# Summing the last squares of the RMS norm with TensorE instead of VectorE

### What is the reference?

```python
def _rmsnorm(x, g):
    xf = x.astype(jnp.float32)
    y = xf * lax.rsqrt(jnp.mean(xf * xf, axis=-1, keepdims=True) + RMS_EPS)
    return y.astype(x.dtype) * g
# per layer
#   h = _rmsnorm(x, norm_attn[l]);  x = x + mixers(h, w_in[l], ..., w_out[l])
#   h = _rmsnorm(x, norm_mlp[l]);   x = x + _mlp(h, w_up[l], w_down[l])
# at the end: y = _rmsnorm(x, norm_final)
```

### Which lines change?

The last step, q = 3, is no longer added by VectorE. `norm_sums` waits for three additions instead of four, sums `xsum` (steps 0 to 2) over its partitions as before, and then adds to the same columns of PSUM the partition sums of the two squares of step 3, read straight from slot 1 of `xsq`. It waits for each of these squares when it comes to it. So TensorE does 18 one-column products at each norm where it did 6, and VectorE two additions of 128x576 less.

```diff
-        sq, sq_pair, sq_add = ev("squares", 8), ev("squares_paired", 3), ev("squares_added", 4)
+        sq, sq_pair, sq_add = ev("squares", 8), ev("squares_paired", 2), ev("squares_added", 3)
...
             def norm_sums(r, odd, B):
 
                 ones, S = const["all_ones"][:], B[:, 400:400 + NT]
-                pe.wait_ge(sq_add.sem, sq_add.at(r, 4))
+                pe.wait_ge(sq_add.sem, sq_add.at(r, 3))
                 pe.sem_inc(waits_taken_pe, 1)
-                for t in range(NT):
-                    for rows in (slice(0, P),) if t < 4 else (low, high):
-                        last = mm(S[rows, t:t + 1], xsum[odd][:, t * P:t * P + ROWS[t]], ones[:, 0:1],
-                                  start=(t == 0), stop=True, skip_group_check=True)
+                for e in range(3):
+                    if e:
+                        pe.wait_ge(sq.sem, sq.at(r, 6 + e))
+                        pe.sem_inc(waits_taken_pe, 1)
+                    squares = xsum[odd] if e == 0 else xsq[odd][:, 1, e - 1, :]
+                    for t in range(NT):
+                        for rows in (slice(0, P),) if t < 4 else (low, high):
+                            last = mm(S[rows, t:t + 1], squares[:, t * P:t * P + ROWS[t]], ones[:, 0:1],
+                                      start=(e == 0 and t == 0), stop=(e == 2), skip_group_check=True)
                 last.then_inc(n_sum.sem, 1)
...
             def add_squares(r, q, odd):
 
+                if q == 3:
+                    return
                 dve.wait_ge(sq.sem, sq.at(r, 2 * q + 2))
...
-            for q in range(4):
+            for q in range(3):
                 add_squares(0, q, 0)
...
-                    if u == U_UP:
-                        add_squares(l * 2 + 1, 3, 1)
...
-                add_squares(l * 2 + 2, 3, 0)
```

### Where does the old version spend its time?

One profiled execution on the slowest core, in us unless ns is written; L12 is line 12 of the kernel. 1 busy time (PEld: TensorE's weight loads), 2 busy tenths in 40 slices (PEclk: granted clock), 3 DMA queues, 4 the chain that ended last, 5 costly groups with the idle time before them and its releaser, 6 DMA issues.

```text
span 2328.2 us, 43538 instructions
## 1 busy us (share of the span) xinstructions
PE 2238.4 (96%) x13592; PEld 1599.4 (69%) x13592; DVE 897.8 (39%) x2384; ACT 566.9 (24%) x1356; POOL 646.7 (28%) x719
## 2 busy tenths in 40 slices
PE   7999999999999999999999999999999899999998
PEld 4545567676766777777745455777676677777776
DVE  2013754343344222336510157434344522233374
ACT  2102651111123412220211046311111233221202
POOL 0002760101043443444100047410102424343340
PEclk9999999999999999999999999999999999999999
DMA  9633017888864444454375410388878545444441
GB/s 355 247 140 96 1 55 272 310 287 297 295 253 155 183 168 169 174 204 181 116 271 199 150 48 0 141 305 284 307 283 292 224 152 185 171 185 169 168 169 41
DMA packets 128818, 448.19 MB, mean 193 GB/s; under 512 B 17953, under 2 KB 89890, under 8 KB 107554
## 3 DMA queue, kind: packets, MB, share of 16 engines
q1 hardware_dynamic: 118768, 416.45, 48.8%
q10 hardware_dynamic: 9906, 29.98, 3.7%
HBM read 435.76 MB, written 152.57 MB: 253 GB/s over the span
## 4 chain that ended last, share of the span: by engine, by line
PE 89%; DVE 4%; issue 4%; POOL 1%; ACT 1%; DMA 1%; DVEq 0%; SPq 0%; POOLq 0%; ACTq 0%
PE bank L1062 39%; PE bank L1145 14%; PE bank L1358 10%; PE bank L1426 3%; PE bank L1534 3%; PE bank L1293 2%; PE bank L1325 2%; PE bank L1305 2%; PE bank L1158 1%; PE bank L1480 1%; PE bank L1559 1%; POOL zone L919 1%; PE bank L1506 1%; PE bank L1536 1%; PE bank L1543 1%
## 5 line engine op out<-in xcount | busy, mean ns | idle before, releaser
L1062 PE MATMUL bank<-zone,ring 128*128 128x288 f32 x1664 | 424.8, 407 | 9.0 <-DVE zone L1697 6.4
L1062 PEld LDWEIGHTS bank<-zone,ring 128*128 128x128 f32 x1664 | 314.8, 190 | 102.0 <-DVE zone L1697 11.8
L1062 PE MATMUL bank<-zone,w 128*128 128x288 f32 x1408 | 353.5, 406 | 0.0
L1145 PE MATMUL bank<-ring,hT 128*128 128x512 f32 (+2 forms) x800 | 330.1, 566 | 6.5 <-ACTq L749 5.0
L1062 PEld LDWEIGHTS bank<-zone,w 128*128 128x128 f32 x1408 | 267.5, 190 | 73.9
L1145 PEld LDWEIGHTS bank<-ring,hT 128*128 128x128 f32 (+1 forms) x800 | 147.5, 189 | 158.2 <-issue 147.1
L873 POOL TENSOR_TENSOR w<-ring 128x512 f32<-128x512 f32 x72 | 95.5, 1327 | 544.3 <-PE bank L1062 309.4
L1358 PE MATMUL bank<-ring,w 128*128 128x128 f32 x2048 | 242.5, 277 | 0.0
L1358 PEld LDWEIGHTS bank<-ring,w 128*128 128x128 f32 x2048 | 233.0, 192 | 4.0 <-issue 3.8
L611 ACT COPY zone<-bank 128x288 f32<-128x288 f32 x72 | 28.7, 398 | 559.8 <-PE bank L1062 559.8
L986 POOL TENSOR_TENSOR zone<-constants,stat 128x1024 f32<-128x1024 f32 x16 | 30.3, 1896 | 455.2 <-DVE stat L2056 455.2
(11 more groups left out here) (256 smaller groups left out, 2768.9 us busy)
## 6 DMA issues: line engine op xcount, KB each, us to landing
out_dil_s<-in_state_kv_dil SPq DMA_DIRECT2D x48, 2720.0 KB, 12.1
ring<-in_w_units SPq DMA_DIRECT2D x72, 1024.0 KB, 4.8
zone<-in_dilated_v SPq DMA_DIRECT2D x16, 3072.0 KB, 12.3
ring<-in_cache_kv_cmp SPq DMA_DIRECT2D x256, 128.0 KB, 2.2
ring<-in_cache_kv_sel SPq DMA_DIRECT2D x256, 128.0 KB, 6.3
ring<-in_w_in SPq DMA_DIRECT2D x10, 2048.0 KB, 8.1
zone<-in_dilated_k SPq DMA_DIRECT2D x16, 1280.0 KB, 5.8
zone<-in_dilated_k SPq DMA_DIRECT2D x16, 1024.0 KB, 7.9
```

The lines of the kernel that those rows point to most:

```text
L1062: last = mm(dst[:, 0:HALF], lhs[:, k, :], rhs(k), start=first and k == 0, stop=(k == 3), skip_group_check=True)
L1145: last = mm(dst, hT[:, k, t * P:t * P + ROWS[t]], ring[:, n % 2, k * CH:k * CH + width], start=start and k == 0, stop=stop and k == KT - 1)
```

### How fast was the old version?

| | |
|---|---|
| time, median of 3 (lowest to highest) | 2330.11 us (2325.73 to 2333.2) |
| the profiled execution | 2330.11 us, span 2328.2 us, mean granted TensorE clock 0.994 |
| TensorE (PE) busy | 2238.4 us, 96% of the span, 13592 matmul records |
| VectorE (DVE) busy | 897.8 us, 39% |
| ScalarE (ACT) busy | 566.9 us, 24% |
| GpSimd (POOL) busy | 646.7 us, 28% |
| chain that ended last | PE 89%, DVE 4%, issue 4% |
| the one-column products of `norm_sums` (L1043) | 60 records in all, 12 at each norm, 167 to 353 ns each |
| the adds of L1654 and L1657 | 15 each, 0.75 and 0.76 us each |

### What was predicted before the run?

The prediction took TensorE (PE) to bound the kernel, busy 96% of the span. It summed +8.7 us at the inner norms and -1.0 us at the final norm to +7.7 us, 2337.8 us from 2330.1; it predicted 2337.5 us, range 2332.5 to 2342.

### Faster or slower?

New time over old: 1.0068, so slower.

The changed kernel took 2346.10 us (median of 4, 2341.94 to 2347.63) against 2330.09 us before: 1.0068 times the time, 95% interval 1.0052 to 1.0085, so 16 us slower. The forecast was 2337.5 us with a range of 2332.5 to 2342 (its sum gave 7.7 us slower).

What follows compares the result with a forecast made beforehand.

Steps and rivals of the forecast that it cites:

- TensorE bounds the kernel at the inner norms, and nothing is saved there by taking adds off VectorE: At the four inner norms: squares' sum ready microseconds before TensorE came, which runs without a gap, so nothing is saved.
- Two more passes cost 2.2 us at each inner norm, 8.7 us together: At the four inner norms: a pass takes 1.09 us at full clock, two more 2.2 us, all on the path, +8.7 us.
- At the final norm TensorE is released earlier, ahead of the fall of the clock, and 1.0 us is saved: At the final norm: the third add releases TensorE; three passes at 1.09 us end at about 2315.0, not 2316.0, saving 1.0 us.
- The last transposes run at half clock again: Behind the final norm's sums: after a gap of about 2.7 us, half clock expected as before (24 matmuls in 5.26 us).
- Three passes at half clock at the final norm would bring 2341 us, near the upper end of the range: Slower case at the final norm: three passes at half clock take 6.5 us and bring 2341 us; no separate chance given.

### Why was the prediction wrong?

The main cause of the measured 16 us is in two parts: about half is TensorE's time for the 96 one-column records added at the four norms inside the layers, and about half is TensorE's clock, which falls from 1.00 to 0.50 during or just behind the 36 one-column records in a row and stays down for 3 to 7 us, over the weight products that follow. The forecast (2337.5 us, range 2332.5 to 2342) had the first half and not the second. With the same passes put apart between weight products the changed kernel took 2338.6 us, not 2346.1; the kernel before with 24 one-column records added at each inner norm, and nothing else changed, took 2348.1 us, and with wide records of the same duration 2339.3 us.

- *TensorE bounds the kernel at the inner norms, and nothing is saved there by taking adds off VectorE.* Right. The ten adds that went (VectorE's busy time fell by 6.5 us) were awaited by nobody at these norms.
- *Two more passes cost 2.2 us at each inner norm, 8.7 us together.* Right as the price of the records: with the clock kept up, the kernels with passes apart and with wide records were 8.2 and 9.0 us over the kernel before. Wrong as the price of the change, and this is the step that failed. The 1.09 us were read from a pass of twelve records at a clock of 1.00, and were carried over to three passes in a row as if the clock did not depend on what TensorE executes. In the profiled execution the sixteen weight records behind the first norm took 9.61 us in place of 7.13. Over the four norms the clock cost 12.3 us there. In the timed executions it cost less, 7.5 us by the medians with passes together and apart; their mean granted clocks were 0.990 to 0.993, against 0.988 in the profiled one.
- *At the final norm TensorE is released earlier, ahead of the fall of the clock, and 1.0 us is saved.* The release was right (the gap shrank from 2.78 to 0.65 us), the saving was not: the clock fell within the longer row of one-column records, the sum took 4.35 us and not 3.3, and ended 6.96 us after the start of the transposes in place of 6.90. The forecast reckoned the clock only with the idle gap, and held it at full speed for three passes. Nor was the old pass at half clock a fixed price: three profiled executions with the old final norm took 19.11, 19.02 and 17.64 us from the first transposes to the end, and two with the new one 19.15 and 18.06. Differences between executions of the same code are larger than the 1.0 us that was forecast, so a saving or a loss of that size cannot be read from them. Which of the row, the 0.65 us gap and the transposes ahead of it brings the clock down there, no run separates.
- *The last transposes run at half clock again.* Right in the profiled execution: 24 records in 5.34 us at a granted clock of 0.50, 5.26 us before. It is not so in every execution: with the passes apart at the inner norms, and this norm unchanged, they took 4.43 us, the last 1.1 us at a granted clock of 1.00.
- *Three passes at half clock at the final norm would bring 2341 us, near the upper end of the range.* The clock was seen as a risk, but only where TensorE had been idle. At the inner norms, where it is never idle, the risk was not priced; in the profiled execution the norm with 24 more records took 5.6 us longer at three of the four, 3.5 us of it for the clock, and 4.1 us longer at the third, 1.9 us of it for the clock; that takes the time past the range.

The Trainium skill, "TensorE: Matmul & The Clock Gate", section "What's actually happening", says that a hardware monitor sets the clock by how busy TensorE has lately been. This trace agrees only if "busy" is not read as the busy share of the profile, which was 1.00 us in each microsecond while the clock fell. The same page, in its box on the warm-up in that section, says that the clock's switching differs from execution to execution of one kernel; the runs agree: over five executions of the kernel with 24 one-column records added, the mean granted clock went from 0.989 to 0.994 and the time from 2351.5 to 2342.4 us.

What stays open: what it is in a row of one-column records that lets the clock fall. The wide records that did not do it differ from them in three ways, in the number of moving columns, in the number of weight loads (10 for 24) and in the operand (squares for ones), and no run takes these one by one. Nor was a row between 12 and 36 records tried. Of the 22.4 us by which the profiled execution was longer than that of the kernel before, the stretches between the norms hold 2.4 us; 1.6 us of them are 40 attention records that ran mostly at half clock behind a wait, in 3.77 us in place of 2.17, with code that the change does not touch.

### What carries over to other kernels?

A row of small products on a saturated TensorE has two prices: its own time, and what it does to the clock of the dense products behind it. Read the granted clock stretch by stretch behind such a row, as no wait and no idle time shows the second price; the sign of it here was untouched products that took twice their time (4.21 us in place of 2.10). If the small products must be done, put them apart between dense ones, which here gave back 7.5 of 16 us; and on an engine that is the bottleneck anyway, adding to TensorE to spare an engine at 39% was a loss of 8 us even so.

### What did the runs show of the hardware that was not expected?

- TensorE's granted clock fell from 1.00 to 0.50 while its busy share was 1.00 us in each microsecond, during 36 one-column float32 records in a row or up to 1.2 us behind them, and came back 3 to 7 us later, among products of 288 or 512 columns. After twelve such records in a row it stayed at 1.00 at all inner norms of the kernel before, and also with three rows of twelve put apart by 2 to 3.5 us of dense products.
- With 36 in a row the fall was not certain: it came at four of four inner norms in the profiled execution of the changed kernel, and at two of four in that of the kernel with 24 records added to the 12.
- An idle gap did not settle the clock either. Behind the same gap of 2.8 us twelve one-column records took 2.15 us at a granted clock of 0.50 in one profiled execution and 1.24 us at 0.94 in another.
